# Identity products and a split weight rounding in the first stage, and later bias masks in the retention loop

**Profiler page.** The page is one execution under the profiler, slowest core; times in us unless marked ns, Lnnn a source line. Parts: engine busy times, 40 slices in busy tenths (PEclk is TensorE's granted clock), DMA queues, the critical chain, the costliest instruction groups (busy, mean ns, idle before and its releaser), DMA issues.

```text
span 976.9 us, 14631 instructions
## 1 busy us (share of the span) xinstructions
PE 950.3 (97%) x5381; PEld 798.9 (82%) x5381; DVE 505.0 (52%) x1063; ACT 627.5 (64%) x1190; POOL 683.7 (70%) x546
## 2 busy tenths in 40 slices
PE   6999999999999999999999899999998999999998
PEld 5898777888888798888878788888887887788887
DVE  3734655654554555877854565555446231233652
ACT  7644668656556776877978766556567465675541
POOL 4986736756668786797779576666797864775663
PEclk9999999999999999999999999999999999999999
DMA  9774434765555556557457456565555537734221
GB/s 334 239 226 163 155 104 138 271 243 190 189 198 173 161 156 216 149 167 248 171 185 223 143 186 213 178 210 172 186 190 190 176 117 273 250 110 157 87 87 44
DMA packets 124950, 177.58 MB, mean 182 GB/s; under 512 B 13185, under 2 KB 86797, under 8 KB 124685
## 3 DMA queue, kind: packets, MB, share of 16 engines
q1 hardware_dynamic: 120701, 168.91, 52.5%
q10 hardware_dynamic: 4176, 7.71, 2.3%
HBM read 175.47 MB, written 5.24 MB: 185 GB/s over the span
## 4 chain that ended last, share of the span: by engine, by line
PE 85%; ACT 5%; DVE 5%; POOL 2%; issue 1%; DMA 1%; ACTq 0%; DVEq 0%; POOLq 0%
PE PS L614 16%; PE PS L552 14%; PE PS L554 13%; PE PS L553 13%; PE PS L615 8%; PE PS L660 4%; PE PS L555 3%; PE PS L557 3%; PE PS L556 3%; POOL wlo L538 2%; PE PS L898 1%; PE PS L909 1%; DVE arena L1927 1%; PE PS L1054 1%; ACT whi L1287 1%
## 5 line engine op out<-in xcount | busy, mean ns | idle before, releaser
L538 POOL TENSOR_TENSOR wlo<-raw,whi 128x512 fp32r<-128x512 f32 (+1 forms) x510 | 663.5, 1337 | 264.7 <-ACT whi L1287 248.6
L614 PE MATMUL PS<-TT,whi 128*128 128x512 f32 x672 | 238.0, 398 | 0.0
L552 PE MATMUL PS<-whi,TT 128*128 128x512 f32 (+1 forms) x512 | 203.9, 398 | 9.2 <-DVE TT L1904 6.6
L554 PE MATMUL PS<-whi,TT 128*128 128x512 f32 (+1 forms) x512 | 197.4, 386 | 0.0
L553 PE MATMUL PS<-wlo,TT 128*128 128x512 f32 (+1 forms) x512 | 197.2, 385 | 0.0
L615 PE MATMUL PS<-TT,wlo 128*128 128x256 f32 x672 | 188.5, 281 | 0.0
L1927 DVE SCALAR_TENSOR_TENSOR arena<-PS,cols,arena 128x255 f32<-128x255 f32 (+1 forms) x272 | 118.6, 478 | 120.8 <-ACT arena L1430 93.2
L1287 ACT ACTIVATE whi<-raw 128x1024 fp32r<-128x1024 f32 (+1 forms) x142 | 148.4, 1045 | 43.1 <-PE PS L554 37.3
L614 PEld LDWEIGHTS PS<-TT,whi 128*128 128x128 f32 x672 | 126.3, 188 | 31.0
L1288 ACT ACTIVATE whi<-raw 128x1024 fp32r<-128x1024 f32 (+1 forms) x142 | 147.7, 1040 | 0.0
L552 PEld LDWEIGHTS PS<-whi,TT 128*128 128x128 f32 x512 | 97.0, 189 | 38.5 <-issue 13.0
(11 more groups left out here) (257 smaller groups left out, 1272.6 us busy)
## 6 DMA issues: line engine op xcount, KB each, us to landing
raw<-in_ffn_w_up_dram SPq DMA_DIRECT2D x44, 1024.0 KB, 5.1
raw<-in_w_in_dram SPq DMA_DIRECT2D x23, 1024.0 KB, 5.1
raw<-in_ffn_w_down_dram SPq DMA_DIRECT2D x22, 1024.0 KB, 5.0
raw<-in_c_w_in_dram SPq DMA_DIRECT2D x16, 1024.0 KB, 5.3
raw<-in_ab_w_in_dram SPq DMA_DIRECT2D x14, 1024.0 KB, 7.3
raw<-in_c_w_out_dram SPq DMA_DIRECT2D x8, 1024.0 KB, 5.8
raw<-in_ab_w_out_dram SPq DMA_DIRECT2D x4, 1024.0 KB, 4.9
raw<-in_c_w_in_dram SPq DMA_DIRECT2D x8, 512.0 KB, 5.2
```

Of the source, the lines that this page charges most:

```text
L538: i = nc.gpsimd.tensor_tensor(lo_of(n)[:, c:e], raw[n % NRAW][:, c:e], hi_of(n)[:, c:e].bitcast(F32), ALU.subtract)
L552: mm(o, ah, wh, start=first, stop=False)
L554: return mm(o, al, wh, start=False, stop=last)
L614: mm(PS[:, b0 + m, :], h[:, c:c + P], TT[:, k, :, :].rearrange("p a b -> p (a b)"), start=k == 0, stop=False)
```

**Starting point.**

- median of 3 runs: 979.86 us (978.34 to 981.33)
- profiled execution, its own time: 978.7 us
- its span: 976.9 us
- PE busy: 950.3 us (97%)
- POOL busy: 683.7 us (70%)
- ACT busy: 627.5 us (64%)
- DVE busy: 505.0 us (52%)
- chain that ended last, share of PE: 85%
- granted clock of TensorE, mean; lowest of 40 slices: 0.998; 9 tenths or more

**Reference program.**

```python
def rms_norm(x, g):
    xf = x.astype(jnp.float32)
    y = xf * lax.rsqrt(jnp.mean(xf * xf, axis=-1, keepdims=True) + EPS)
    return (y * g.astype(jnp.float32)).astype(x.dtype)

# layer 0
hn = rms_norm(x, norm_mix_pre[layer])
m = retention_na_mixer(hn, ab_w_in[i], ab_ret_decay_logit[i], ab_ret_gn_g[i], ab_na_rpb[i], ab_w_out[i])

# in neighborhood_attention: the keys in reach, and their bias
valid = (kcols[None, :] >= cstart[:, None]) & (kcols[None, :] < cstart[:, None] + NA_WIN_C)
...
bias = rpb[:, dr[:, None, :, None], dc[None, :, None, :]].astype(f32)
```

**Modification.** Three edits. TensorE gets seven products of the 128 x 128 identity with itself, into a PSUM bank that nothing reads: four ahead of the first transposes, three behind them. ScalarE copies the gain column first, rounds the first half of slot 0, then the first two blocks of the activations, then the second half of slot 0, then the other six blocks. VectorE adds four masks behind head 5 and four behind head 7 (counted from 0), where it had added two behind each of heads 4 to 7.

```diff
+            def warm_ident(bank, n):
+
+                for _ in range(n):
+                    mm(PS[:, bank, 0:P], ident, ident, start=True, stop=True)
...
             tr(PS[:, 0, 0:8], rowm, ident[0:8, 0:8]).then_inc(*done("mix0_T"))
+            warm_ident(3, 4)
             norm_T(0)
+            warm_ident(3, 3)
             pe.wait_ge(*at("mix0_col"))
             block_tm("rq", 0, ("n", 0))
...
                     sqrt_of(("n", l, t), st[:, 2 + t:3 + t], st[:, t:t + 1], D)
-                    if t == 1:
-                        high(0)
                 act.wait_ge(*at("mix0_T"))
                 act.activation(cols[:, col_at["mix0"]:col_at["mix0"] + 8], PS[:, 0, 0:8], ACT.Copy)\
                     .then_inc(*done("mix0_col"))
+                act.wait_ge(*at(f"w_raw{0}", 0))
+                h = slots[0][1] // 2
+                act.activation(hi_of(0)[:, 0:h], raw[0][:, 0:h], ACT.Copy).then_inc(*done("w_hi_half", 0))
                 act.wait_ge(*at("mix0_col"))
-                T_hi(("n", l), KD, 0, norm_bank(l), lambda k: col(gain, k))
+                T_hi(("n", l), 2, 0, norm_bank(l), lambda k: col(gain, k))
+                act.activation(hi_of(0)[:, h:2 * h], raw[0][:, h:2 * h], ACT.Copy).then_inc(*done("w_hi", 0))
+                nxt[0] = 1
+                T_hi(("n", l), KD, 0, norm_bank(l), lambda k: col(gain, k), 2)
...
-                if h == 4:
+                if h == 5:
                     dve.wait_ge(*at("load_na"))
-                if h >= 4:
-                    for k in (2 * h - 8, 2 * h - 7):
+                if h in (5, 7):
+                    for k in range(2 * h - 10, 2 * h - 6):
                         v = nabias[:, k, :].rearrange("p (a b) -> p a b", a=6)
                         i = tt(v, v, bc(cc("nm"), 1, 6), ALU.add)
```

**Estimate beforehand.** The prediction took TensorE, busy for 97% of the span, to bound the kernel. Its terms, 0.5 + 0.7 + 0.2 = 1.4 us from 979.9, gave 978.5 us, between 976.6 and 980.3.

**Outcome.** About level: a run takes 0.24% less time than it did.

The changed kernel took 977.19 us (median of 12 runs, 976.41 to 978.59); the kernel before took 979.64 us (12 runs, 978.34 to 981.92). The ratio is 0.9976 with a 95% interval of 0.9968 to 0.9983: 2.45 us by the medians, about 0.25%.

The account below looks back on a forecast made before the run.

Parts of the forecast that it names:

- within 0.3%: Whole kernel: the forecast case that the time changes by no more than 0.3% either way, given a chance of 0.84.
- Masks: Retention loop, heads 4 and 5: moving the two masks between them removes TensorE's 0.19 us wait, for 0.2 us.
- Earlier first product: First stage: with the weight rounding split, the first projection product starts some 0.5 us sooner.
- Clock: First projection products: identity products close a 1.31 us gap, raising TensorE's clock sooner; 0.7 us, half of 1.35 at most.
- The rival: First stage: slow identity products without a clock rise, and GpSimd's low half late, give 981 us; slower had chance 0.04.

**Why the prediction was right, and which of its sizes were not.**

The prediction said 978.5 us (976.6 to 980.3), a gain of 1.4 us made of 0.5 us of earlier start, 0.7 us of clock and 0.2 us of masks. The kernel took 977.19 us, 2.45 us less than before. Direction, range and "within 0.3%" held; the sizes inside the sum did not.

**The main cause of the measured gain** is the move of the eight masks of the neighbourhood bias, which stood two behind each of heads 4 to 7 of the retention loop, to four behind head 5 and four behind head 7. With this edit alone the kernel took 978.04 us against 979.80 us of the kernel before on the same chip: 1.8 us, where the whole change brought 2.45 us, and 1.98 us when it was run again on another chip. Without the identity products, with masks moved and rounding split, it was 2.01 us. The first stage adds little that can be measured.

**Why the move is worth so much is not shown.** Traces account for 0.40 us of it. One reading is a wait for a transfer: the masks need the bias tables, whose sixteen transfers land at about the time VectorE gets there (VectorE waited for them by up to 0.74 us in a trace), and in the kernel before that wait would stand between the decay of heads 4 and 5, in front of TensorE. It agrees with the kernel that had the identity products, the masks in place and the transfers queued 6 us earlier: 977.98 against 980.08 us. But the identity products alone, with 979.80 us, are no firm contrast to it: five of their twelve executions had a mean granted clock under 0.998, and the intervals of the two ratios overlap (0.9972 to 0.9990 and 0.9956 to 1.0015). And in no trace did TensorE wait more than 0.19 us for head 5, not even where VectorE had waited 0.30 us for the tables. A second reading is TensorE's clock late in the kernel: executions with a mean granted clock of 0.994 to 0.997 were 16 of 80 in the kernel before (the executions of 992 us left out) and none of 22 in the changed one. That is not the whole either, since with the masks moved alone the executions at 0.998 or above still have a median 2.0 us lower (977.44 against 979.46 us).

**Masks: right direction, size off (0.2 us).** The prediction took TensorE's 0.19 us wait for head 5 as the worth of the move, and the trace gives 0.40 us: 1.79 us ahead behind head 5 against 1.39 ahead in front of it. The median moved by 1.8 us. The mis-sized term is this one, a wait read in one execution and taken for the worth of its removal in all.

**Earlier first product: seen, but taken back.** Said 0.5 us, with the three identity products behind the transposes holding TensorE to about 12.0 us. The clock rose about when they began (they took 0.87 us, against 1.49 us in the kernel without the four products ahead), the first projection product started at 11.54 us, and it came 0.74 us sooner after the start of the transposes (4.25 instead of 4.99 us). But GpSimd's low parts of the weights run 46.02 us without a gap in either kernel, and with a high clock TensorE runs into them: the lead of 1.96 us at 46.5 us was 1.38 us at the retention loop. With all but the split rounding the loop was reached at 54.73 us, with it at 54.79 and 54.68 us, and the times were 977.51 and 977.75 us on one chip: the split adds nothing measurable.

**Clock: mechanism right in the traces, its worth not measurable.** Said 0.7 us, half of the 1.35 us lost on slow products. In the traces the identity products bring the whole of it: in all seven profiled executions of kernels with the four products ahead of the transposes, the products were 0.23 us apart from the second projection product on. In the four without them they came to that at 15.4, 16.6, 12.9 us and, once, before the first product. So part of what the prediction read as the cost of the gap was the chance of that execution, and a gap of 1.15 us did no harm when the four products ran ahead. The Trainium skill, "TensorE: Matmul & The Clock Gate", section "What's actually happening", says that one kernel shows more or fewer slow products from run to run. The traces agree: the kernel before and the one with the masks alone moved are the same up to the retention loop, and one had seven slow products, the other none. In the medians the identity products are worth half a microsecond at most, less than the spread of the runs: 1.98 to 2.45 us below the kernel before with all three edits, 2.01 us without them. Alone they had the median of the kernel before, 979.80 us, or 0.8 us less where only executions at a mean granted clock of 0.998 or above are compared.

**That the sum came within 1.1 us of the measured gain is in part luck.** Two terms, 1.2 us together, brought little in the medians, and the third, 0.2 us, stood where 1.8 us were measured. The stated range held a gain of nothing as well.

**The rival** (slower, by slow identity products and a late low half of the first slot) did not come: the identity products behind the transposes ran at the higher clock, and the low half, which GpSimd began at 11.65 instead of 11.01 us, held up one weight load of TensorE by 0.17 us.

**What to carry to other kernels.**

The wait that one trace shows in front of the bounding engine is not the worth of its removal: here 0.19 us were seen and the median moved by 1.8 us. Run each edit alone, many times, and look at the single executions with their granted clock before the medians are compared: five executions at a lower clock out of twelve can hide a gain of 0.8 us. A gain in the first stage is worth what the next floor behind it lets through, here a 46 us chain of GpSimd that no edit touched. A clock that rises at a different moment in each execution has to be judged from several traces.

**What the runs showed of the hardware.**

The moment at which TensorE's clock first rises differed by more than four microseconds between executions (before 12.3 us with only the masks moved, 16.6 us with the split rounding and the masks moved), although the mean granted clock was 0.998 in both.

The clock also fell again late in the kernel, in ten of eleven traces (the kernel before, the changed one and nine experiments), at 335 to 345, 736 to 746 or 880 to 890 us (granted clock 0.83 there, once 0.66). The last place was costly. With the identity products ahead of the transposes but not behind them, the execution was 0.46 us ahead of the changed kernel at 883.4 us; eight products ran 0.43 us apart, and it ended 1.1 us behind: some 1.6 us. From 872 to 883 us TensorE had been busy without a gap in both (11.00 of 11 us), with products as small as 64 x 16 among them; why the clock fell in one and not in the other is not shown.

VectorE and GpSimd held each other up. One VectorE subtraction of 128 x 2048, both operands in SBUF, took 3.17 us and stretched a GpSimd piece from 1.30 to 3.33 us. Two bias masks on VectorE took 2.67 us while GpSimd was at work and 1.02 us while it was idle. The Trainium skill, "SBUF — State Buffer", section "Who interferes with whom", says that a VectorE instruction with two SBUF inputs contends with a GpSimd one that reads SBUF, and these numbers agree.
